# Bias rows and their ones on all 128 array rows, zeros below, and their load behind the first six weight units

## The chip, the cores and the metric

The kernel runs on one core of one Trainium2 chip. The metric is the device time of one execution in microseconds (us); lower is better. The time before is the median of three runs.

## The reference

Two blocks are computed on 256 tokens of width 1024, in float32. The change touches the first one: a conformer convolution with a modulated norm in front, and a squared-relu MLP behind.

```python
def conformer_conv(h, n_seg, w_pw1, b_pw1, w_dw, b_dw, ln_g, ln_b, w_pw2, b_pw2):
    u = h @ w_pw1 + b_pw1
    a, gate = jnp.split(u, 2, axis=-1)
    u = a * jax.nn.sigmoid(gate)
    u = dwconv(u.reshape(B * n_seg, L // n_seg, D), w_dw).reshape(B, L, D) + b_dw
    u = jax.nn.silu(layer_norm(u, ln_g, ln_b))
    return u @ w_pw2 + b_pw2
```

`h` is `rms_norm(x) * (1 + scale) + shift`, and scale and shift are products of `silu(c)` with the weight `w_mod`. The biases in question are `b_pw1` (its two halves, for `a` and for the gate) and `b_pw2`. The second block is two layers of three kinds of attention and a gated MLP; it isn't changed.

## The kernel before

**Weights.** All weights come as one stream of units of up to 128 x 2048 floats (1 MB). SP issues their loads in a fixed order, each into a slot that must be free (`weights`, L510 to L522); six slots serve the first block. The first six units are, in order: a quarter of the scale weights (for VectorE), the first quarter of the first pointwise weights `pw1`, a quarter of the shift weights (for TensorE), then again scale, shift, and the second quarter of `pw1`.

**Splitting.** A product in float32 is made of three passes on TensorE in a faster format. ScalarE writes the high part of a weight unit (L635), VectorE the low part (L1101), and TensorE multiplies high by high, low by high, high by low (`three`, L1713). Activations are split in the same way; their low part for `pw1` is L1225.

**The first product.** `pw1` has two halves of columns, c = 0 and 1, each with four groups of 256 input rows. For each group VectorE needs scale and shift (`group_input`): it makes two dot products with the scale weights (L1168), adds up scale (L1183, L1186) and shift (L1201, from TensorE's column sums L1837), applies them (L1219), writes the low part of the weight unit (L1101, `feed`) and the low part of the activations (L1225). TensorE's order is written out by hand: before group 0 some matmuls on constants that keep it busy (L1896), then for each group both token blocks, with the quarter products of the next shift weights (L1818) between.

**The bias.** The bias rows are added by TensorE. A small table of 48 rows in memory holds each of the three bias vectors twice, in rows 0 to 2 and in rows 32 to 34, zeros elsewhere. It is loaded into the space of `sig` (L555), which the sigmoids take over later. In `bias_rows` VectorE converts its first 35 rows to the faster format into `brows` (L1231), replaces rows 32 to 34 by the remainder of that conversion (L1234), and makes `pick` (L1238): for each vector i a 35 x 128 block with ones in rows i and 32 + i. The matmul `pick[i].T @ brows` then adds vector i to all 128 tokens of a block. There are six pairs of them: four in `pw1_part` (L1860), at the end of each half of the columns and each token block, and two at the start of the second pointwise product (`open_pw2`, L1970). `bias_rows` runs on VectorE right behind group 0:

```python
            for i in range(GROUPS):
                group_input(i)
                if i == 0:
                    bias_rows()
```

**Queues.** On SP the table's load stands fifth, behind `vectors`, the identity and the two halves of `x`, and ahead of the six units; four small tables (L557 to L560) and the next units follow. GpSimd (Pool) fills three constants at the start (L1029 to L1031) and then waits for ScalarE's sums of squares.

Of the kernel before, what the change touches and what calls it, by code (L numbers as in the profile page):

```python
# [14 lines left out]
P = 128  # L15
D = 1024
# [38 lines left out]
EARLY_SLOTS = 6  # L55
# [127 lines left out]
UNITS, STREAM = plan_units()  # L183
# [41 lines left out]
ROWS = ("b_pw2", "b_pw1a", "b_pw1g")  # L225
LOW_ROW = 32
# [11 lines left out]
def build(nc, stream, x, p_t, vectors, rows, rel, consts, dft_tables, taps, tap_bias, out):  # L238

    ctx = ExitStack()  # L240
    with ctx:
# [12 lines left out]
        gh = sb("gh", [P, 5, SEQ], F32R)  # L254
        gl = sb("gl", [P, 5, SEQ], F32R)
# [25 lines left out]
        ident = table[:, C_ID:C_ID + P]  # L281
# [46 lines left out]


        stack_rows = one["sig"][0:STACK_ROWS, :]  # L330
        rows_raw = one["sig"][0:LOW_ROW + len(ROWS), :]
        brows = gh[0:LOW_ROW + len(ROWS)].rearrange("p k m -> p (k m)")[:, 0:D]
        pick = gl[0:LOW_ROW + len(ROWS)].rearrange("p k m -> p (k m)")[:, 0:len(ROWS) * P].rearrange("p (i m) -> p i m", i=len(ROWS))
        rb = one["yb"][0:BUCKETS + 1, 0:HD]
        padded_hot = one["yb"][0:STACK_ROWS, 512:512 + HOT]
        hot = one["yb"][0:BUCKETS + 1, 512:512 + HOT]
# [170 lines left out]
        def _(sp):  # L507
            def weights(units):
                for u in units:
                    old = u["before"]  # L510
                    if old:
                        if old["split"]:

                            sp.wait_ge(S["lo_done"], old["s"] + 1)
                        else:
                            if "d" in old:
                                sp.wait_ge(S["dot_done"], 2 * old["d"] + 2)
                            else:
                                sp.wait_ge(S["mod_used"], copies(old["m"]))
                    n = u["kts"] * u["cols"]  # L520
                    src = stream[u["offset"]:u["offset"] + P * n].rearrange("(p n) -> p n", p=P)
                    sp.dma_start(raw_of(u, n), src).then_inc(landed[u["slot"]], 16)  # L522
# [29 lines left out]
            sp.dma_start(ident, consts[:, C_ID:C_ID + P]).then_inc(S["in_ident"], 16)  # L552
            for b in range(NB):
                sp.dma_start(h[:, b, :], x[b * P:(b + 1) * P, :]).then_inc(S[f"in_x{b}"], 16)
            sp.dma_start(stack_rows, rows["stack"]).then_inc(S["in_rows"], 16)  # L555
            weights(UNITS[0:EARLY_SLOTS])
            sp.dma_start(rb, rel).then_inc(S["in_tables"], 16)  # L557
            sp.dma_start(padded_hot, consts[0:STACK_ROWS, C_HOT:C_HOT + HOT]).then_inc(S["in_tables"], 16)
            sp.dma_start(dft, dft_tables).then_inc(S["in_tables"], 16)
# [467 lines left out]
        @block.gpsimd  # L1027
        def _(pool):
            nc.gpsimd.memset(pow_half[:], -0.5).then_inc(S["init_p"], 1)  # L1029
            nc.gpsimd.memset(neg_ones[:], -1.0).then_inc(S["init_p"], 1)  # L1030
            nc.gpsimd.memset(one["ones"], 1.0).then_inc(S["init_p"], 1)  # L1031
            pool.wait_ge(S["init_p"], 3)

            def rstds(n):
                for b in range(NB):
                    k = 2 * (n % 2) + b
                    pool.wait_ge(S["sumsq"], nval(n, b))
                    nc.gpsimd.tensor_scalar(var[:, k:k + 1], ss[:, k:k + 1], 1.0 / D, EPS, ALU.mult,
                                            ALU.add).then_inc(S["var_done"], 1)
                    pool.wait_ge(S["var_done"], nval(n, b))  # L1040
                    nc.gpsimd.tensor_tensor(rstd[:, k:k + 1], var[:, k:k + 1], pow_half[:, 0:1],
                                            ALU.pow).then_inc(S["rstd_done"], 1)

            rstds(0)

            for b in range(NB):
                pool.wait_ge(S["ln_var"], b + 1)
                nc.gpsimd.tensor_tensor(ln_rstd[:, b:b + 1], ln_var[:, b:b + 1], pow_half[:, 0:1], ALU.pow).then_inc(S["ln_rstd"], 1)
            rstds(1)
            def edge_roots(e, n, *blocks):  # L1050

                for b in blocks or range(NB):
                    if e == 0:
                        pool.wait_ge(S["edge_var"], roots(0, b) - 1)
                        nc.gpsimd.tensor_tensor(rstd[:, b:b + 1], half_var[:, 4 * b:4 * b + 1], pow_half[:, 0:1],
                                                ALU.pow).then_inc(S["edge_rstd"], 1)
                    pool.wait_ge(S["edge_var"], roots(e, b))
                    k, at = 2 * (n % 2) + b, 4 * b + 2 if e == 0 else b
                    nc.gpsimd.tensor_tensor(rstd[:, k:k + 1], half_var[:, at:at + 1], pow_half[:, 0:1],
                                            ALU.pow).then_inc(S["edge_rstd"], 1)  # L1060

            for layer in range(LAYERS):
                n = 3 + 3 * layer
                edge_roots(layer, n, 0)
                if layer == 0:
                    pool.wait_ge(S["in_gain"], 16)
                    for c in range(2):
                        cs = slice(c * CHUNK, (c + 1) * CHUNK)
                        pool.wait_ge(S["edge_h"], edge_value(0, 1, c))
                        nc.gpsimd.tensor_tensor(xs[:, 1, cs], h[:, 1, cs], gain[:, 0, cs], ALU.mult).then_inc(S["edge_f"], 1)  # L1070
                edge_roots(layer, n, 1)
                pool.wait_ge(S["lora_sq"], 4 * layer + 4)
                nc.gpsimd.tensor_scalar(lvar[:, :, 0], lss[:, :, 0], 1.0 / QL, EPS, ALU.mult, ALU.add).then_inc(S["lora_var"], 1)
                nc.gpsimd.tensor_scalar(lvar[:, :, 1], lss[:, :, 1], 1.0 / KVL, EPS, ALU.mult, ALU.add).then_inc(S["lora_var"], 1)
                pool.wait_ge(S["lora_var"], 2 * layer + 2)
                nc.gpsimd.tensor_tensor(lrstd[:].rearrange("p b c -> p (b c)"), lvar[:].rearrange("p b c -> p (b c)"),
                                        pow_half[:], ALU.pow).then_inc(S["lora_rstd"], 1)
                rstds(n + 1)
                rstds(n + 2)
            edge_roots(LAYERS, LAST)  # L1080
# [3 lines left out]
        def _(dve):  # L1084
# [142 lines left out]
            def bias_rows():  # L1227

                n = len(ROWS)
                dve.wait_ge(S["in_rows"], 16)  # L1230
                nc.vector.tensor_copy(brows, rows_raw).then_inc(S["pick_done"], 1)  # L1231
                dve.wait_ge(S["pick_done"], 1)
                low_rows = slice(LOW_ROW, LOW_ROW + n)
                nc.vector.tensor_tensor(brows[low_rows], rows_raw[low_rows], brows[low_rows].bitcast(F32),  # L1234
                                        ALU.subtract).then_inc(S["pick_done"], 1)
                first_ones, second_ones = (ident[0:LOW_ROW + n, c:c + n].rearrange("p (i a) -> p i a", a=1)
                                           .broadcast_to([LOW_ROW + n, n, P]) for c in (0, LOW_ROW))
                nc.vector.tensor_tensor(pick, first_ones, second_ones, ALU.add).then_inc(S["pick_done"], 1)  # L1238

            for i in range(GROUPS):  # L1240
# [1376 lines left out]
```

## Time and profile before

| | us |
|---|---|
| median of three runs | 1011.45 |
| range of the runs | 1011.24 to 1011.48 |
| span of the profiled execution | 1008.9 |
| TensorE busy, share of the span | 982.8, 97% |
| VectorE busy | 625.9, 62% |
| ScalarE busy | 501.2, 50% |
| Pool busy | 29.4, 3% |

The profiled execution's span runs from its first to its last instruction. A run's time also holds what lies around the span: of the profiled execution only the span is given, and the median of the runs is 2.6 us above it. Times in the rows are us from the start of the span; PE is TensorE, PEld its weight loads, DVE VectorE, ACT ScalarE, POOL GpSimd, SPq the queue of SP. `scratch` is the space in which `sig`, the stage and many others lie; `raw` and parts of `scratch` are the slots of weight units.

### The profile page before, as it was taken

Reading aid. Unit: us, or ns where it says so; the run is one execution under the profiler, and the core shown is the slowest. Engines: PE = TensorE matmul, PEld = TensorE weight load, DVE = VectorE, ACT = ScalarE, POOL = GpSimd, SP = SyncE. Lnnn points to the kernel's source line nnn. Section 1 sums busy time; section 2 is a strip of 40 time slices with the busy share of each in tenths; the row PEclk is TensorE's granted clock in tenths of the full one; section 3 lists DMA queues with packets and bytes.
Section 4 is the critical chain, followed back from the end, with each engine's and each line's share of the span. In section 5 each row is a group of like instructions: output and inputs, shape, how many; then the busy total and the mean of one; then the engine's idle time right before and its main releaser. Section 6 shows DMA issues by size and latency. Waiting matters only on the chain.

```text
span 1008.9 us, 13430 instructions
## 1 busy us (share of the span) xinstructions
PE 982.8 (97%) x5588; PEld 833.9 (83%) x5588; DVE 625.9 (62%) x766; ACT 501.2 (50%) x628; POOL 29.4 (3%) x49
## 2 busy tenths in 40 slices
PE   7999999999999999999999999999999999999996
PEld 6665899999988998878888888889987888888885
DVE  5777866564457569765454545763987655555565
ACT  4445465445445447654444344653565544444453
POOL 0000100000002000010000000010000100000010
PEclk9999999999999999999999999999999999999999
DMA  9979747676342633345555556445324455455521
GB/s 336 418 300 351 308 162 278 258 281 253 136 156 112 241 103 120 123 159 209 190 186 189 186 193 216 143 150 188 128 82 168 161 208 204 172 204 172 203 105 42
DMA packets 31222, 196.60 MB, mean 195 GB/s; under 512 B 3891, under 2 KB 5992, under 8 KB 10168
## 3 DMA queue, kind: packets, MB, share of 16 engines
q1 hardware_dynamic: 31162, 195.75, 52.7%
q8 instruction: 44, 0.72, 0.3%
q14 instruction: 16, 0.13, 0.0%
HBM read 194.67 MB, written 2.05 MB: 195 GB/s over the span
## 4 chain that ended last, share of the span: by engine, by line
PE 81%; DVE 11%; issue 3%; DMA 2%; ACT 2%; SPq 0%; POOL 0%; DVEq 0%; POOLq 0%; ACTq 0%
PE ps L1713 59%; PE ps L2069 8%; PE ps L2137 5%; DVE lo L1101 3%; DMA scratch<-stream 2%; ACT hi L635 1%; PE ps L2391 1%; PE ps L2273 1%; DVE scratch L1511 1%; PE ps L1799 1%; PE ps L2164 1%; DVE scratch L1571 1%; DVE scratch L1528 1%; PE ps L1818 0%; PE ps L2294 0%
## 5 line engine op out<-in xcount | busy, mean ns | idle before, releaser
L1101 DVE TENSOR_TENSOR lo<-raw,hi 128x2048 fp32r<-128x2048 f32 (+6 forms) x139 | 309.1, 2227 | 223.8 <-ACT hi L635 223.7
L635 ACT ACTIVATE hi<-raw 128x2048 fp32r<-128x2048 f32 (+3 forms) x139 | 262.0, 1889 | 140.8 <-PE ps L1713 120.7
L1713 PE MATMUL ps<-hi,xh 128*128 128x512 f32 (+2 forms) x708 | 277.9, 393 | 6.3 <-DVE lo L1101 3.1
L1713 PE MATMUL ps<-lo,xh 128*128 128x512 f32 (+2 forms) x708 | 272.2, 384 | 0.0
L1713 PE MATMUL ps<-hi,xl 128*128 128x512 f32 (+2 forms) x708 | 271.9, 384 | 0.0
L1713 PEld LDWEIGHTS ps<-hi,xh 128*128 128x128 f32 x708 | 133.5, 189 | 40.7 <-issue 7.8
L1713 PEld LDWEIGHTS ps<-lo,xh 128*128 128x128 f32 x708 | 133.4, 188 | 25.6
L1713 PEld LDWEIGHTS ps<-hi,xl 128*128 128x128 f32 x708 | 133.5, 189 | 23.1
L1713 PE MATMUL ps<-hi,gh 128*128 128x512 f32 (+2 forms) x308 | 118.5, 385 | 0.0
L1713 PE MATMUL ps<-lo,gh 128*128 128x512 f32 (+2 forms) x308 | 118.1, 384 | 0.0
L1713 PE MATMUL ps<-hi,gl 128*128 128x512 f32 (+2 forms) x308 | 118.1, 383 | 0.0
L1713 PEld LDWEIGHTS ps<-lo,gh 128*128 128x128 f32 x308 | 57.9, 188 | 11.4
L1713 PEld LDWEIGHTS ps<-hi,gh 128*128 128x128 f32 x308 | 57.9, 188 | 10.9
L1713 PEld LDWEIGHTS ps<-hi,gl 128*128 128x128 f32 x308 | 57.9, 188 | 10.8
L2069 PE MATMUL ps<-xh,hi 128*128 128x256 f32 x224 | 63.4, 283 | 0.0
L2069 PE MATMUL ps<-xh,lo 128*128 128x256 f32 x224 | 63.4, 283 | 0.0
L2069 PE MATMUL ps<-xl,hi 128*128 128x256 f32 x224 | 63.4, 283 | 0.0
L2137 PE MATMUL ps<-xh,hi 128*128 128x256 f32 x192 | 55.2, 288 | 0.7 <-DVE lo L1101 0.7
L2137 PE MATMUL ps<-xl,hi 128*128 128x256 f32 x192 | 54.3, 283 | 0.0
L2137 PE MATMUL ps<-xh,lo 128*128 128x256 f32 x192 | 54.3, 283 | 0.0
L975 ACT ACTIVATE scratch<-ps,rstd 128x256 f32<-128x256 f32 x44 | 20.8, 473 | 55.3 <-PE ps L1713 55.3
L991 ACT ACTIVATE gh<-ps 128x256 fp32r<-128x256 f32 x40 | 13.2, 382 | 65.9 <-PE ps L2391 65.9
(275 smaller groups left out, 1161.6 us busy)
## 6 DMA issues: line engine op xcount, KB each, us to landing
raw<-stream SPq DMA_DIRECT2D x142, 1024.0 KB, 4.8
scratch<-stream SPq DMA_DIRECT2D x22, 1024.0 KB, 7.3
raw<-stream SPq DMA_DIRECT2D x4, 1020.0 KB, 4.8
raw<-stream SPq DMA_DIRECT2D x4, 896.0 KB, 5.6
raw<-stream SPq DMA_DIRECT2D x2, 864.0 KB, 4.5
raw<-stream SPq DMA_DIRECT2D x2, 768.0 KB, 4.2
raw<-stream SPq DMA_DIRECT2D x2, 680.0 KB, 6.0
h<-x SPq DMA_DIRECT2D x2, 512.0 KB, 4.7
```

The costliest lines, as they stand in the source:

```text
L635: nc.scalar.activation(hi[:, u["s"] % SPLIT_SLOTS, 0:n], raw_of(u, n), ACT.Copy).then_inc(S["hi_done"], 1)
L975: nc.scalar.activation(silu2[:, b, :], ps[:, gate_bank(j, b), 0:FF_CHUNK], ACT.Silu, scale=scale).then_inc(S["silu_g"], 1)
L991: nc.scalar.activation(dst[:, 0:2, b * P:(b + 1) * P], ps[:, 6 + b, 0:2 * P].rearrange("p (k m) -> p k m", k=2), ACT.Copy).then_inc(S["gh_ ...
L1101: nc.vector.tensor_tensor(lo[:, slot, first:n], raw_of(u, n)[:, first:n], hi[:, slot, first:n].bitcast(F32), ALU.subtract).then_inc(S["lo_ ...
L1511: nc.vector.scalar_tensor_tensor(out=work[b], in0=r[:, k, :], scalar=iw[:, b, head:head + 1], in1=in1, op0=ALU.mult, op1=ALU.add).then_inc ...
L1528: nc.vector.match_replace(work[b], top8[:, b, :], work[b], TAKEN).then_inc(S["topk_step"], 1)
L1571: nc.vector.tensor_scalar(pm[b][:, hh, :], pm[b][:, hh, :], row_inv[:, c:c + 1], None, ALU.mult).then_inc(S["m_norm"], 1)
L1713: ins = nc.tensor.matmul(out, l, r, start=start and i == 0, stop=stop and i == 2, skip_group_check=skip)
L1799: ins = nc.tensor.transpose(ps[:, 4 + 2 * b + k // 4, (k % 4) * P:(k % 4 + 1) * P], xs[:, b, k * P:(k + 1) * P], ident)
L2069: ins = nc.tensor.matmul(out_, w[:, k, cs], a[:, kk, :], start=(kk == 0 and c % 2 == 0 and i == 0), stop=(kk == KT - 1 and i == 2), skip_g ...
L2137: ins = nc.tensor.matmul(ps[:, bank + c // 2, (c % 2) * SEQ:(c % 2 + 1) * SEQ], w[:, k, cs], a[:, kk, :], start=(kk == 0 and c % 2 == 0 an ...
L2164: nc.tensor.matmul(ps[:, t_ // 2, (t_ % 2) * SEQ:(t_ % 2 + 1) * SEQ], w[:, k, cs], a[:, k0 + k, :], start=(k == 0 and t_ % 2 == 0 and i == ...
```

## The change

The table's load moves behind the six weight units and waits for a fourth constant of Pool, which clears the whole of `sig` (128 x 1024 floats). `rows_raw`, `brows` and `pick` get all 128 rows instead of 35: rows 48 to 127 of the table's space hold the zeros that Pool wrote, and `pick` has zeros in all rows but i and 32 + i, as before. The order on VectorE and on TensorE and the number of their instructions stay.

```diff
-        rows_raw = one["sig"][0:LOW_ROW + len(ROWS), :]
-        brows = gh[0:LOW_ROW + len(ROWS)].rearrange("p k m -> p (k m)")[:, 0:D]
-        pick = gl[0:LOW_ROW + len(ROWS)].rearrange("p k m -> p (k m)")[:, 0:len(ROWS) * P].rearrange("p (i m) -> p i m", i=len(ROWS))
+        rows_raw = one["sig"]
+        brows = gh[:].rearrange("p k m -> p (k m)")[:, 0:D]
+        pick = gl[:].rearrange("p k m -> p (k m)")[:, 0:len(ROWS) * P].rearrange("p (i m) -> p i m", i=len(ROWS))
...
+            weights(UNITS[0:EARLY_SLOTS])
+            sp.wait_ge(S["init_p"], 4)
             sp.dma_start(stack_rows, rows["stack"]).then_inc(S["in_rows"], 16)
-            weights(UNITS[0:EARLY_SLOTS])
             sp.dma_start(rb, rel).then_inc(S["in_tables"], 16)
...
             nc.gpsimd.memset(one["ones"], 1.0).then_inc(S["init_p"], 1)
+            nc.gpsimd.memset(one["sig"], 0.0).then_inc(S["init_p"], 1)
             pool.wait_ge(S["init_p"], 3)
...
-                first_ones, second_ones = (ident[0:LOW_ROW + n, c:c + n].rearrange("p (i a) -> p i a", a=1)
-                                           .broadcast_to([LOW_ROW + n, n, P]) for c in (0, LOW_ROW))
+                first_ones, second_ones = (ident[:, c:c + n].rearrange("p (i a) -> p i a", a=1)
+                                           .broadcast_to([P, n, P]) for c in (0, LOW_ROW))
```

## Rows read from the trace of the kernel before

**Rows 1.** The page: its first line, and its part 4 by engine

```profile
span 1008.9 us, 13430 instructions
...
PE 81%; DVE 11%; issue 3%; DMA 2%; ACT 2%; SPq 0%; POOL 0%; DVEq 0%; POOLq 0%; ACTq 0%
```

**Rows 2.** Chain of waits, 0 to 100 us: start, us, what

```profile
5.68 19.52 DMA scratch<-stream
...
25.23 1.93 ACT hi L635
```

**Rows 3.** TensorE in order of time: start, us, instruction, idle before and releaser

```profile
30.22 0.47 PE L1713 MATMUL ps<-hi,xh 128*128 128x512 f32 x1 [1.60 <-DVE xl L1225]
```

**Rows 4.** Loads to landing: the table (DMA issues), then fifth and sixth unit (L522)

```profile
scratch<-row_stack SPq DMA_DIRECT2D x1, 192.0 KB, 5.9
...
L522 SPq DMA_DIRECT2D scratch<-stream x1: 557/557/557, 5.1 to 5.1; - x1
...
DMA to landing us min/median/max: 15.6/15.6/15.6
...
L522 SPq DMA_DIRECT2D scratch<-stream x1: 468/468/468, 5.7 to 5.7; - x1
...
DMA to landing us min/median/max: 19.5/19.5/19.5
```

**Rows 5.** Stretches (last column GB/s); then the instruction queue's transfers, 20.5 to 23

```profile
6.60:8.40 1.80, 1.30 (x12) 1.11 (x10) 0.68 (x1) 0.86 (x2) 0.75 (x2) 1.00 0.94 253
8.40:21.00 12.60, 8.74 (x65) 7.49 (x66) 8.30 (x15) 6.72 (x9) 0.74 (x2) 0.87 1.02 422
21.00:25.20 4.20, 4.20 (x31) 2.85 (x30) 4.09 (x8) 0.38 (x1) 0.00 (x0) 0.97 1.01 313
...
q8 instruction: 1, 0.02, 2.8%
```

**Rows 6.** VectorE in order of time, 18 to 31 us

```profile
19.99 0.68 DVE L1231 CAST gh<-scratch 35x1024 fp32r<-35x1024 f32 x1
...
21.95 0.55 DVE L1238 TENSOR_TENSOR gl<-table 35x384 fp32r<-35x384 f32 x1
22.43 1.21 DVE L1168 SCALAR_TENSOR_TENSOR raw<-raw,scratch 128x1024 f32<-128x1024 f32 x1
...
25.79 0.16 DVE L1201 TENSOR_TENSOR scratch<-ps,scratch 128x2 f32<-128x2 f32 x1 [0.60 <-PE ps L1837]
...
27.18 2.29 DVE L1101 TENSOR_TENSOR lo<-scratch,hi 128x2048 fp32r<-128x2048 f32 x1 [0.38 <-ACT hi L635]
29.39 0.68 DVE L1225 TENSOR_TENSOR xl<-scratch,xh 128x512 fp32r<-128x512 f32 x1
```

**Rows 7.** Stretches: us, busy PE PEld DVE ACT POOL, granted clock, DMA share, GB/s

```profile
311.00:315.00 4.00, 1.86 (x10) 1.54 (x10) 3.83 (x6) 2.67 (x5) 2.26 (x2) 0.97 0.00 0
315.00:318.40 3.40, 3.40 (x16) 3.38 (x15) 2.65 (x2) 0.00 (x0) 0.65 (x2) 0.53 0.82 301
```

**Rows 8.** TensorE in order of time: the first, the second and the last bias pair

```profile
50.27 0.73 PE L1860 MATMUL ps<-gh,gl 35*128 35x512 f32 x2
...
54.60 0.39 PE L1713 MATMUL ps<-lo,xh 128*128 128x512 f32 x1
54.92 0.73 PE L1860 MATMUL ps<-gh,gl 35*128 35x512 f32 x2
...
55.92 0.40 PE L1713 MATMUL ps<-hi,xl 128*128 128x512 f32 x1
56.15 0.39 PE L1713 MATMUL ps<-lo,xh 128*128 128x512 f32 x1
...
99.18 0.73 PE L1970 MATMUL ps<-gh,gl 35*128 35x512 f32 x2
```

**Rows 9.** Pool in order of time: a constant, and its first work behind them

```profile
0.75 0.20 POOL L1030 MEMSET neg_ones<- 128x128 f32 x1
...
6.86 0.19 POOL L1038 TENSOR_SCALAR var<-ss 128x1 f32<-128x1 f32 x1 [5.76 <-ACT xs L648]
```

## The prediction

> **What bounds the kernel now.** I read the page first, then the chain of waits over the first 100 us, then the landings of the first loads, VectorE and TensorE in order of time, and the granted clock. TensorE holds 81% of the chain that ended last, over a span of 1008.9 us [rows 1]: a delay of TensorE is kept to the end unless an idle stretch that doesn't itself follow from TensorE swallows it. The median of the runs shown is 1011.45 us, 2.6 us above the span of the profiled execution; what lies around the span doesn't change, so I add my sum to the median.
>
> The beginning is another matter. There the chain runs through one transfer, the sixth weight unit, issued at 5.68 and waited for until 25.2; ScalarE's high part follows [rows 2], then VectorE's low parts, and TensorE starts the second group of the first pointwise product at 30.22 after 1.60 us idle [rows 3]. So I have to price what decides the 30.22, and what TensorE does between 50 and 100 us.
>
> **The move of the load: what it gives.** The rings give the loads back in the order of issue. The bias table (192 KB) is issued at 2.57 and lands 5.9 later, at 8.5; the fifth unit lands at 5.1 + 15.6 = 20.7 and the sixth at 5.7 + 19.5 = 25.2 [rows 4]. From 8.4 to 21.0 the rings move 422 GB/s, so one unit of 1 MB takes 2.5 us; while the table is written, from 6.6 to 8.4, only 253 [rows 5]. The table thus costs the units behind it its own 197 kB and the (422 - 253) x 1.8 = 304 kB that were not moved: 501 kB / 422 = 1.2 us. The lower bound is its bytes alone, 197/422 = 0.5 us. I take 1.2, since the slow stretch is where the table is. The units then land 1.2 us earlier and the sixth at 24.0. It stays later than the 20.7 - 1.2 + 2.5 = 22.0 that the order alone would give, because from 21.0 to 25.2 the rings move only 313 GB/s, with an instruction load on one ring and small tables behind the unit [rows 5]. TensorE comes to the product, which follows the third unit, some 1.2 us earlier too, and I let the instruction load move along with it.
>
> **The move of the load: what it costs.** VectorE ends the first group's low part and goes to the bias rows at 19.99, with no wait: the table has been there since 8.5. Conversion, subtraction and ones end at 22.43, which is 2.44 us; then come the dot products of group 1 and its low parts [rows 6]. Now the table stands behind six units. It lands after the sixth, 24.0 in my sum, by the 0.5 of its bytes at least and the 1.2 it costs today at most; I take 24.6, near the lower figure because on most rings the table is done while one ring still holds the sixth unit back. Bounds: 22.0 + 0.3 = 22.3 if no ring lags, 25.2 + 0.9 = 26.1 if the units gain nothing.
>
> VectorE reaches this wait at about 18.8 (everything ahead of it follows the earlier units) and stands until 24.6. Queued behind the wait on VectorE are the dot products, the scale and shift of group 1, its low weights and its low activations; TensorE waits for the last of these. From 22.43 to the end of the low activations (29.39 + 0.68 = 30.07) are 7.64 us, of which 0.60 was a wait for TensorE and 0.38 a wait for ScalarE [rows 6]; both have ended long before in the new order, which leaves 6.66. So TensorE starts group 1 at 24.6 + 2.44 + 6.66 + 0.15 (from VectorE's end to TensorE's start) = 33.85 instead of 30.22: **+3.6 us**, between +1.3 (22.3) and +5.1 (26.1). The 1.2 us that the units gain is already in this; nothing else of it survives, because the first group's TensorE work, which starts some 1.2 us earlier, ends in the same wait.
>
> **The clock.** TensorE then stands idle from about 27.4 to 33.9, over 6 us. At 311 to 315 it worked 1.86 of 4.0 us in two bursts with waits between them, and the next 3.4 us were granted 0.53, the lower level of 1.2 GHz [rows 7]. An idle of 6 us is worse than that stretch, so I expect a slow stretch at the restart. A whole one costs half of its 3.4 us, 1.7; part of it falls into the idle time, where it costs nothing, and a second one may follow. I take **+1.0 us**, bounds 0 and 2.
>
> **The matmuls on all rows.** Twelve bias matmuls in six pairs, the first at 50.27, the last at 99.18, each pair in the middle of full-array work [rows 8]. At full clock one 512-column matmul of the product follows the other by 0.23 (55.92 to 56.15). Around the pair at 54.92 the four steps from 54.60 to 55.92 take 1.32 instead of 0.92 [rows 8]: 0.40 us extra going from 128 rows to 35, within the pair, and back. With 128 rows on both operands nothing distinguishes the bias matmul from its neighbours, so three pairs with full-array work on both sides give 3 x 0.4 and the three that have a narrower operation on one side (waves, modes, column quarters) about half, 3 x 0.2: **-1.8 us**. Bounds: 0 if the row count isn't the reason, -2.4 with 0.4 for each. Up to the column sums behind the last pair TensorE's chain has no slack for VectorE to eat, so I count it whole.
>
> **The rest.** Pool's clearing: 128 columns took 0.20, so 1024 take at most 8 x 0.20 = 1.6 us, done before 3 us; Pool's next work comes at 6.86 after 5.76 us idle [rows 9]. Without that cover it would delay the first square roots by its own length. SP's new wait is met when SP comes to it at about 5.7, behind the six units; the tables and four more units queued behind it there wait in the rings or for buffers anyhow. Cost 0. VectorE's three operations get more rows and the same number of columns; a 512-column operation on 128 rows takes 0.68 [rows 6] against 0.55 for 384 on 35, the same for each column: 0, at most 0.1.
>
> Sum: 3.6 + 1.0 - 1.8 = +2.8, that is a span of 1011.7 and a run of **1014.3 us**.
>
> **Rivals.**
> 1. The bias matmuls gain nothing. Each of them lasts as long as its full-array neighbours (0.73 for two, overlapping), so the 0.40 could belong to the change of operands and not of rows, and would stay. Then 1014.3 + 1.8 = 1016.1. Against it: the matmuls of the product change operands all the time, at 0.23. The Trainium skill, "TensorE: Matmul & The Clock Gate", section "LDWEIGHTS (loading the stationary operand)", says that a load of 32 rows takes as long as one of 128; taken as a rule for the pair it gives this rival. Chance 0.12.
> 2. The wait is short. If the instruction load doesn't meet the sixth unit, the table is there at 22.3, the delay is 1.3, the idle time is too short for the clock to fall, and the 1.8 pays for it: 1011.45 + 1.3 - 1.8 = 1011.0. For it: that load hits one ring by chance of timing. Against it: TensorE reaches the product at a fixed place of its program. Chance 0.20.
> 3. Faster: no wait at all, because the table lands before VectorE comes to it. It decides at about 19 to 20 us. Then the units' 1.2 us count, the sixth lands at 24.0, group 1 starts 1.2 earlier, and with the 1.8 the run takes 1008.4. Against it: the landings stand in the order of issue, 2.5 us apart, and six units need 15 us after the input rows. Chance 0.08.
>
> **How the numbers follow.** The forecast keeps 0.60. Its own range is 1011.5 to 1017.1: the bounds of the wait around 3.6 by 1.5 (the outermost together are unlikely), the clock's 0 to 2, the pairs' 0.6 either way. With the rivals, 1010.9 to 1017.2 leaves out rival 3, the upper part of rival 1 and the worst of the wait and the clock together, under 2 in 10. A measurement of this kernel tells about 0.2%, 2.0 us, from no change. Slower by more: nearly all of the forecast and of rival 1, 0.70. Within it: rival 2 and the forecast's lower edge, 0.22. Faster: rival 3, 0.08.
>
> **What would show it.** In the profile of the changed kernel: the table lands between 23.5 and 25.5; VectorE has one idle stretch of 4 to 6 us ahead of the conversion of the bias rows, ended by that transfer; the third to fifth units land 1.2 us earlier; TensorE's wait ahead of group 1 grows from 1.6 to about 6 us, with a granted clock near one half behind it; the step into, within and out of the bias pairs is 0.23 everywhere. I am wrong if VectorE doesn't wait there, if TensorE makes up the delay before 100 us, or if the steps at the pairs stay at 0.33.

## The result, and the profile after

| | before | after |
|---|---|---|
| median (us) | 1011.47 | 1014.09 |
| lowest and highest of 8 runs | 1011.18 to 1012.35 | 1012.86 to 1016.32 |
| span of the profiled execution | 1008.9 | 1010.8 |
| time of that execution | not given | 1012.86 |

The ratio is 1.003, with a 95% interval of 1.0021 to 1.0039: the change makes the kernel slower by 2.6 us, between 2.1 and 3.9. The profiled execution is the fastest of its eight, so its span shows less of the loss (1.9) than the median does. Line numbers are one or two higher than before.

TensorE's share of the chain that ended last is 81% as before, VectorE's 12% instead of 11 [rows 1].

**The landings.** DMA issues of the changed kernel, the bias table's transfer and the time to landing of the sixth unit, as in [rows 4]:

```profile
scratch<-row_stack SPq DMA_DIRECT2D x1, 192.0 KB, 17.6
...
DMA to landing us min/median/max: 16.8/16.8/16.8
```

The sixth unit is issued at 5.2 and lands at 22.0 instead of 25.2; the fifth lands at 19.1 instead of 20.7. The table is issued at 5.67 and lands at 23.28.

**VectorE**, in order of time, as in [rows 6]:

```profile
17.83 0.69 DVE L1227 TENSOR_TENSOR xl<-scratch,xh 128x512 fp32r<-128x512 f32 x1 [0.45 <-ACT xh L705]
23.30 0.70 DVE L1233 CAST gh<-scratch 128x1024 fp32r<-128x1024 f32 x1 [4.78 <-DMA scratch<-row_stack]
...
25.75 1.22 DVE L1170 SCALAR_TENSOR_TENSOR raw<-raw,scratch 128x1024 f32<-128x1024 f32 x1
...
31.55 0.68 DVE L1227 TENSOR_TENSOR xl<-scratch,xh 128x512 fp32r<-128x512 f32 x1
```

One idle stretch of 4.78 us, ended by the table. Conversion, subtraction and ones take 2.45 us (23.30 to 25.75) on all rows, 2.44 on 35: more rows cost VectorE nothing. The low activations of group 1 come 5.80 us after that (25.75 to 31.55).

**TensorE**, in order of time: the starts of groups 1 and 2 of the product, the first bias pair, the second with its neighbours, and the last, as in [rows 3] and [rows 8]:

```profile
32.38 0.76 PE L1715 MATMUL ps<-hi,xh 128*128 128x512 f32 x1 [6.30 <-DVE xl L1227]
...
42.27 0.47 PE L1715 MATMUL ps<-hi,xh 128*128 128x512 f32 x1 [0.31 <-DVE xl L1227]
...
53.65 0.61 PE L1862 MATMUL ps<-gh,gl 128*128 128x512 f32 x2
...
57.86 0.39 PE L1715 MATMUL ps<-lo,xh 128*128 128x512 f32 x1
58.09 0.62 PE L1862 MATMUL ps<-gh,gl 128*128 128x512 f32 x2
58.54 0.39 PE L1715 MATMUL ps<-hi,xh 128*128 128x512 f32 x1
58.77 0.39 PE L1715 MATMUL ps<-hi,xl 128*128 128x512 f32 x1
...
101.10 0.61 PE L1972 MATMUL ps<-gh,gl 128*128 128x512 f32 x2
```

Group 2 in the kernel before:

```profile
38.78 0.47 PE L1713 MATMUL ps<-hi,xh 128*128 128x512 f32 x1 [0.27 <-DVE xl L1225]
```

Group 1 starts 2.16 us later than before (32.38 against 30.22), after 6.30 us idle. Group 2 started at 38.78 before and starts at 42.27: 3.49 later, so 1.33 us were lost between the two. The first bias pair comes 3.38 later, the last 1.92 later. The four steps around the second pair take 0.91 us (57.86 to 58.77), 0.23 each, where they took 1.32 [rows 8].

**Stretches**: us, busy PE PEld DVE ACT POOL, granted clock, DMA share, GB/s, as in [rows 5] and [rows 7]:

```profile
20.80:23.30 2.50, 2.50 (x23) 1.83 (x15) 0.00 (x1) 1.65 (x2) 0.00 (x0) 1.00 1.08 208
28.00:35.20 7.20, 2.82 (x6) 1.82 (x6) 6.67 (x15) 1.09 (x2) 0.00 (x0) 0.54 1.03 418
...
312.60:316.60 4.00, 1.84 (x10) 1.58 (x10) 3.77 (x5) 2.67 (x5) 2.31 (x2) 1.00 0.00 0
316.60:320.00 3.40, 2.61 (x19) 2.13 (x17) 2.70 (x2) 0.61 (x2) 0.59 (x2) 1.00 0.84 296
```

From 28.0 to 35.2 TensorE is granted 0.54. The lower level of 1.2 GHz holds from 28.6 to 35.4 (granted 0.50), so it begins within the idle time and reaches 3.0 us past the start of group 1. The rings move only 208 GB/s around the landings of the sixth unit and the table. The last two rows are for the section on the hardware. What the slow clock takes stands in the chain of waits (start, us, what), at the first six matmuls of group 1 and of group 2:

```profile
32.38 2.90 PE ps L1715 x6
...
42.27 1.63 PE ps L1715 x6
```

2.90 us instead of 1.63: 1.27 of the 1.33 that were lost.

**Pool**, a cleared `sig` and its first work behind it, as in [rows 9]:

```profile
1.04 0.96 POOL L1033 MEMSET scratch<- 128x1024 f32 x1
...
6.73 0.19 POOL L1040 TENSOR_SCALAR var<-ss 128x1 f32<-128x1 f32 x1 [4.74 <-ACT xs L649]
```

The clearing takes 0.96 us and 4.74 us of waiting are left behind it: it costs nothing.

So the loss in this execution is 2.16 (wait) + 1.33 (clock) - 1.88 (rows) = 1.6 us. The 1.88 comes from comparing the same matmuls in both traces: 3.49 us late at group 2, 1.61 late from 137 us on, behind all pairs. The span is 1.9 longer. Of the other 0.3, 0.2 arises between about 660 and 716 us. The kernel with all rows and the load in front loses the same 0.2 there, and a third execution of the changed kernel doesn't, so it isn't shown to belong to the change.

### The profile page after: what moved, and what is told of

Same layout as the page of the kernel before. It is cut to its first block, busy times and chain, and to the rows that moved or that the text cites. A ratio compares the mean times of both kernels' runs of the same rounds, so it can differ in the third digit from the quotient of the medians.

```text
span 1010.8 us, 13431 instructions
## 1 busy us (share of the span) xinstructions
PE 980.4 (97%) x5588; PEld 832.5 (82%) x5588; DVE 625.8 (62%) x766; ACT 501.0 (50%) x628; POOL 30.6 (3%) x50
## 4 chain that ended last, share of the span: by engine, by line
PE 81%; DVE 12%; issue 3%; DMA 2%; ACT 2%; SPq 0%; POOL 0%; DVEq 0%; POOLq 0%; ACTq 0%
PE ps L1715 59%; PE ps L2071 8%; PE ps L2139 5%; DVE lo L1103 3%; DMA scratch<-row_stack 2%; PE ps L2393 1%; PE ps L2275 1%; ACT hi L636 1%; DVE scratch L1513 1%; DVE raw L1170 1%; PE ps L2166 1%; DVE scratch L1573 1%; PE ps L1801 1%; DVE scratch L1530 1%; PE ps L1820 0%
## 5 line engine op out<-in xcount | busy, mean ns | idle before, releaser
L976 ACT ACTIVATE scratch<-ps,rstd 128x256 f32<-128x256 f32 x44 | 20.8, 472 | 55.4 <-PE ps L1715 55.4
```

Of the source, the lines that this page charges most:

```text
L976: nc.scalar.activation(silu2[:, b, :], ps[:, gate_bank(j, b), 0:FF_CHUNK], ACT.Silu, scale=scale).then_inc(S["silu_g"], 1)
```

## The experiments

Ratios are against runs of the kernel before taken beside each experiment, with 95% intervals; its medians there are 1011.25 to 1011.35. The lines come from one execution of each kernel.

### The two halves of the change by themselves

**All rows, the load where it was.** Against the changed kernel:

```diff
-            weights(UNITS[0:EARLY_SLOTS])
             sp.wait_ge(S["init_p"], 4)
             sp.dma_start(stack_rows, rows["stack"]).then_inc(S["in_rows"], 16)
+            weights(UNITS[0:EARLY_SLOTS])
```

> All 128 rows as in the change, but the table's load back ahead of the six units. Theory (three parts: the late table costs a wait, the wait costs clock, the full rows give 1.9 us back): no wait of VectorE at the bias rows, group 1 starts near 30.2 us again, the steps around the bias pairs are 0.23, the run takes 1009.5 us. Rival 'full rows give nothing': 1011.5 us, steps still 0.33. Rival 'the clearing by Pool or SP's wait for it costs': above 1011.5 us.

Measured: 1009.51 (1008.86 to 1011.99, 12 runs) against 1011.33; ratio 0.9983 [0.9975, 0.9992]. TensorE in order of time, group 1 and the second bias pair:

```profile
29.71 0.47 PE L1715 MATMUL ps<-hi,xh 128*128 128x512 f32 x1 [1.12 <-DVE xl L1227]
...
54.46 0.39 PE L1715 MATMUL ps<-lo,xh 128*128 128x512 f32 x1
54.69 0.61 PE L1862 MATMUL ps<-gh,gl 128*128 128x512 f32 x2
55.14 0.39 PE L1715 MATMUL ps<-hi,xh 128*128 128x512 f32 x1
```

Steps of 0.23 and no wait for the table. The rows alone are a gain of 1.8 us, as the prediction's term has it, and neither Pool's clearing nor SP's wait for it eats it. Group 1 starts 0.5 us earlier than before here, because the sixth unit lands at 23.5; group 2 starts at 38.85, no earlier than the 38.78 of before, because ScalarE then waits for the ninth unit until 33.9.

**35 rows, the load behind six units.** Against the kernel before:

```diff
-            sp.dma_start(stack_rows, rows["stack"]).then_inc(S["in_rows"], 16)
             weights(UNITS[0:EARLY_SLOTS])
+            sp.dma_start(stack_rows, rows["stack"]).then_inc(S["in_rows"], 16)
```

> 35 rows and no clearing as in the kernel before, only the table's load behind the six units. Theory: VectorE waits some 4.8 us for the table, group 1 starts at about 32.4 us, the clock falls behind it, and nothing is given back: 1014.1 + 1.9 = 1016.0 us. Rival 'full rows give nothing': 1014.1 us, the same as the change. Rival 'the order is harmless, the full rows cost': 1011.5 us.

Measured: 1016.55 (1014.89 to 1018.36, 6 runs); ratio 1.0049 [1.0037, 1.0062]. VectorE's and TensorE's waits, and the second pair:

```profile
23.28 0.69 DVE L1231 CAST gh<-scratch 35x1024 fp32r<-35x1024 f32 x1 [4.70 <-DMA scratch<-row_stack]
...
32.35 0.77 PE L1713 MATMUL ps<-hi,xh 128*128 128x512 f32 x1 [6.17 <-DVE xl L1225]
...
58.28 0.39 PE L1713 MATMUL ps<-lo,xh 128*128 128x512 f32 x1
58.60 0.73 PE L1860 MATMUL ps<-gh,gl 35*128 35x512 f32 x2
```

The wait is that of the changed kernel to 0.1 us, and the step into the pair is 0.32 again. So the loss belongs to the place of the load (+5.2 us in the medians) and the gain to the rows. The two add up to 3.4 us where the changed kernel has 2.6; the six runs here spread over 3.5 us (and the profiled one lies 1.5 below their median), so the medians don't tell the sizes more closely.

### The clock behind the wait

```diff
                 used(pw1_part(0, i, 1, (0, 1)), None)
+                if i == 0:
+                    keep_busy(24)
```

On the changed kernel: 48 matmuls on constants, as the trace has them, whose result isn't used, fill TensorE's idle time.

> The change with 24 constant matmuls (about 6 us at the full clock) on TensorE behind group 0, in its idle time ahead of group 1; their results are not used. Theory: the wait stays (group 1 at about 32.4 us), but the granted clock stays at 1.0 behind it, and group 2 starts 1.3 us earlier than in the changed kernel's profile (41.0 against 42.27): 1012.3 us, with less spread of the runs. Rival 'the lower clock at the restart costs nothing on the path': 1014.1 us. If the constants run into the end of the wait: up to 0.5 us more.

Measured: 1012.3 (1011.21 to 1016.36, 11 runs); ratio 1.0016 [1.0005, 1.0027]. The stretch from 25, and the one behind the restart:

```profile
25.00:32.60 7.60, 6.65 (x54) 6.28 (x53) 7.39 (x14) 1.09 (x2) 0.00 (x0) 1.00 1.01 419
32.60:38.00 5.40, 5.39 (x35) 3.35 (x36) 3.16 (x9) 2.25 (x3) 0.00 (x0) 1.00 1.02 408
```

TensorE, the starts of groups 1 and 2:

```profile
32.61 0.47 PE L1715 MATMUL ps<-hi,xh 128*128 128x512 f32 x1 [0.95 <-DVE xl L1227]
...
41.16 0.47 PE L1715 MATMUL ps<-hi,xh 128*128 128x512 f32 x1 [0.31 <-DVE xl L1227]
```

The clock stays at 1.00 in this execution; group 1 starts at 32.61, as late as in the changed kernel (32.38), group 2 at 41.16 instead of 42.27. From group 1 to group 2 it is 8.55 us, as in the kernel before (8.56), where the changed kernel took 9.89: that 1.3 is the clock's part, shown by this pair of traces. The medians differ by 1.8, but the runs of the two kernels overlap and that difference alone isn't clear of noise. The smaller spread that I expected didn't come: three of the eleven runs took 1015.1 to 1016.4 at a mean granted clock of 0.994, the other eight 1011.2 to 1013.4 at 0.996 to 0.999. So the filler didn't keep the clock up in every execution; why isn't shown.

### The wait taken away from the other side

**The bias rows later on VectorE.** On the changed kernel, `bias_rows` moves from behind group 0 into group 2, so that VectorE doesn't meet the wait early:

```diff
                 scale_columns(i)
+                if i == 2:
+                    bias_rows()
...
                 group_input(i)
-                if i == 0:
-                    bias_rows()
```

> The change with VectorE's bias rows moved from behind group 0 into group 2, where VectorE waits some 2 us for TensorE's column sums. Theory: no wait for the table, the units' earlier landing now counts, group 1 starts between 27 and 29 us, the full rows give 1.9 us: 1007.0 us (1006 to 1009). Rival 'the earlier units give nothing, another wait takes the place': about 1009.5 us. Rival 'the late bias rows delay group 2 by their 2.4 us': 1010 us or more.

Measured: 1010.06 (1009.48 to 1012.74, 11 runs); ratio 0.9987 [0.9978, 0.9996]. A miss by 3 us. ScalarE's high part of the sixth unit, in order of time:

```profile
24.60 1.92 ACT L636 ACTIVATE hi<-scratch 128x2048 fp32r<-128x2048 f32 x1 [2.51 <-DMA scratch<-stream]
```

and the stretch behind the restart of TensorE:

```profile
29.00:35.80 6.80, 6.21 (x26) 3.70 (x27) 5.43 (x10) 1.38 (x2) 0.00 (x0) 0.51 1.03 418
```

In this execution the sixth unit itself lands at 24.6 instead of 22.0, group 1 starts at 29.59 after 3.13 us idle, and the slow clock stands behind that idle too. This execution took 1011.47, which is 1.4 above the median. The four runs with a mean granted clock of 0.998 still took 1009.5 to 1010.1, so the clock explains only a small part of the miss.

**The same with TensorE kept busy**: that edit and `if i == 0: keep_busy(8)` as above (results unused).

> The late use of the bias rows (bias rows inside group 2, load behind six units, all 128 rows) with 8 constant matmuls on TensorE behind group 0, about 2 us, in its idle time ahead of group 1. Theory (what the late use lost against 1007.0 us is the granted clock, which fell for 6.8 us behind an idle time of 3.1 us): the clock stays at 1.0, six matmuls of the product at the start of group 1 take 1.6 instead of 2.9 us, the run takes 1007.5 us (1006.8 to 1008.5). Rival 'the late bias rows or another wait cost it, not the clock': 1010.1 us as without the constants.

Measured: 1009.29 (1008.37 to 1010.61, 11 runs); ratio 0.9981 [0.9972, 0.9989]. The clock stays at 1.00, but ScalarE now waits for the ninth unit:

```profile
33.57 1.91 ACT L636 ACTIVATE hi<-raw 128x2048 fp32r<-128x2048 f32 x1 [0.87 <-DMA raw<-stream]
```

With the wait and the slow clock both gone the next late thing is the stream of units: the chain of waits runs from the ninth unit through ScalarE and VectorE to group 2, at 38.56 instead of 38.78. A miss by 1.8 us: the 2 us that I had expected on top of the rows' gain aren't there to be had.

**The table behind five units instead of six**, on the changed kernel:

```diff
-            weights(UNITS[0:EARLY_SLOTS])
+            weights(UNITS[0:5])
             sp.wait_ge(S["init_p"], 4)
             sp.dma_start(stack_rows, rows["stack"]).then_inc(S["in_rows"], 16)
+            weights(UNITS[5:EARLY_SLOTS])
```

> The change with the table's load behind five units instead of six. Theory (VectorE's wait for the table sets the start of group 1, and one unit of 1 MB takes 2.5 us): the table lands at about 20.8 us instead of 23.28, VectorE's wait falls from 4.8 to about 2.3 us, group 1 starts near 29.9 us instead of 32.4, TensorE's idle time ahead of it falls below 4 us and the clock costs 0 to 1.3 us: 1009.3 to 1011 us, 1009.9 likely. Rival 'being late at all is what costs, not by how much': 1014.1 us.

Measured: 1010.85 (1010.18 to 1012.34, 11 runs); ratio 0.9997 [0.9988, 1.0006].

```profile
20.92 0.69 DVE L1234 CAST gh<-scratch 128x1024 fp32r<-128x1024 f32 x1 [2.27 <-DMA scratch<-row_stack]
...
30.00 0.47 PE L1716 MATMUL ps<-hi,xh 128*128 128x512 f32 x1 [3.77 <-DVE xl L1228]
```

One unit less in front brings the table 2.4 us earlier, halves VectorE's wait, and takes 3.2 us off the median, inside what was expected: the loss follows the place in the queue.

### How many rows it takes

The all-rows kernel with the load in front, cut to 64 and to 96 rows (in `rows_raw`, `brows`, `pick` and the slices of the identity):

```diff
-        rows_raw = one["sig"]
-        brows = gh[:].rearrange("p k m -> p (k m)")[:, 0:D]
+        rows_raw = one["sig"][0:64, :]
+        brows = gh[0:64].rearrange("p k m -> p (k m)")[:, 0:D]
...
-                first_ones, second_ones = (ident[:, c:c + n].rearrange("p (i a) -> p i a", a=1)
+                first_ones, second_ones = (ident[0:64, c:c + n].rearrange("p (i a) -> p i a", a=1)
```

> The rows alone with the load ahead of the units (as in the run of the rows only), but 64 rows on both operands of the bias matmuls instead of 128. Theory A (what counts is whether the operation spans the whole array; 64 rows are half of it): steps around the pair stay at 0.33, 1011.4 us as before the change. Theory B (any number of rows above 35 helps, or the clearing itself): 1009.5 us.

> As the run with 64 rows, but with 96. Theory A (what counts is whether the operation goes beyond half of the array): steps of 0.23, 1009.5 us as with 128. Theory C (all 128 rows are needed): 1011.4 us.

Measured with 64 rows: 1011.17 (1010.48 to 1012.85, 11 runs); ratio 0.9996 [0.9988, 1.0005]. TensorE around the second pair:

```profile
54.67 0.39 PE L1715 MATMUL ps<-lo,xh 128*128 128x512 f32 x1
54.99 0.73 PE L1862 MATMUL ps<-gh,gl 64*128 64x512 f32 x2
55.65 0.50 PE L1715 MATMUL ps<-hi,xh 128*128 128x512 f32 x1
55.98 0.40 PE L1715 MATMUL ps<-hi,xl 128*128 128x512 f32 x1
```

With 96 rows: 1009.38 (1008.95 to 1010.49, 11 runs); ratio 0.998 [0.9971, 0.9989]:

```profile
55.48 0.39 PE L1715 MATMUL ps<-lo,xh 128*128 128x512 f32 x1
55.70 0.63 PE L1862 MATMUL ps<-gh,gl 96*128 96x512 f32 x2
56.17 0.39 PE L1715 MATMUL ps<-hi,xh 128*128 128x512 f32 x1
```

64 rows keep the steps of 35 (0.32, twice 0.33, 0.33), 96 rows have those of 128. The gain comes in one step between 64 and 96, not in proportion to the rows. The kernel with 64 rows has Pool's clearing and SP's wait as well and gains nothing, so the gain isn't theirs.

### Is there more in the order of the loads?

**All small tables behind nine units**: the late bias rows with TensorE kept busy, bias table and four small tables moved behind the ninth unit, `bias_rows` in group 3:

```diff
             weights(UNITS[0:EARLY_SLOTS])
+            weights(UNITS[EARLY_SLOTS:9])
             sp.wait_ge(S["init_p"], 4)
-            sp.dma_start(stack_rows, rows["stack"]).then_inc(S["in_rows"], 16)
...
             sp.dma_start(padded_taps, taps).then_inc(S["in_tables"], 16)
-            weights(UNITS[EARLY_SLOTS:10])
+            sp.dma_start(stack_rows, rows["stack"]).then_inc(S["in_rows"], 16)
+            weights(UNITS[9:10])
```

> The late use with its constants, and now the bias table and the four small tables behind nine units instead of six, bias rows inside group 3. Theory (in the late use with constants group 2 waits for the ninth unit, which lands at 33.57 us; the tables ahead of it take some 2 us of the rings): the ninth unit lands near 31.5 us, group 2 starts 1 to 1.5 us earlier, 1008.0 us (1007 to 1009). Rival 'the ninth unit isn't the bound, TensorE's own work is': 1009.3 us as before. Rival 'the tables are then late for TensorE's small products in group 1': above 1009.5 us.

Measured: 1009.24 (1008.91 to 1010.55, 11 runs); ratio 0.998 [0.9971, 0.9989]. A miss by 1.2. Two waits come in the place of the one for the ninth unit, for the taps and then for the twelfth unit:

```profile
33.35 0.81 PE L1930 MATMUL ps<-scratch 33*5 33x384 f32 x2 [0.90 <-DMA scratch<-taps]
...
41.99 1.91 ACT L637 ACTIVATE hi<-scratch 128x2048 fp32r<-128x2048 f32 x1 [0.87 <-DMA scratch<-stream]
```

**All rows, bias table in front, the four other tables behind nine units**, against the changed kernel:

```diff
-            weights(UNITS[0:EARLY_SLOTS])
             sp.wait_ge(S["init_p"], 4)
             sp.dma_start(stack_rows, rows["stack"]).then_inc(S["in_rows"], 16)
+            weights(UNITS[0:EARLY_SLOTS])
+            weights(UNITS[EARLY_SLOTS:9])
...
-            weights(UNITS[EARLY_SLOTS:10])
+            weights(UNITS[9:10])
```

> The rows alone (bias table ahead of the units, bias rows behind group 0), with the four small tables behind nine units. Theory: the sixth and the ninth unit both come 1 to 2 us earlier, group 1 starts near 29.2 us, where VectorE's own chain sets it, group 2 follows 0.3 to 1 us earlier than in the rows alone: 1008.8 us (1008 to 1009.5). Rival 'the ninth unit isn't the bound': 1009.5 us.

Measured: 1009.15 (1008.84 to 1010.26, 11 runs); ratio 0.9979 [0.997, 0.9987]. ScalarE, for the twelfth unit:

```profile
42.32 1.91 ACT L637 ACTIVATE hi<-scratch 128x2048 fp32r<-128x2048 f32 x1 [0.86 <-DMA scratch<-stream]
```

Five versions end between 1009.2 and 1009.5: rows alone with 128 or 96, the late bias rows with TensorE kept busy, and these two. All beat the kernel before by about 0.2%; within their intervals they can't be told apart. In the profiles of the last three, and of the rows alone with 128, the chain of waits into the product runs through a unit of the stream (the ninth or the twelfth). That this is what stops the gain there is read from the chains; no run took it away.

### Why the median lies above the profiled execution

The changed kernel itself was profiled twice more, without an edit.

> The changed kernel itself, profiled once more, because its median lies 1.2 above the one execution whose profile I have (span 1010.8). Theory A: what differs between executions is the landing of the bias table, set by whether the instruction load meets the sixth weight unit: then either the table lands near 23.3 again and the span is 1010.5 to 1011.2, or it lands between 24.5 and 26, VectorE's wait is 6 us or more, and the span is longer by nearly that delay, 1012 to 1013.5. Theory B: the landing is 23.3 plus or minus 0.3 in every execution and the span still differs by 1 us or more, so that the difference comes from the granted clock or a later stretch.

> The same as the run before it, one more execution: theory A wants landing and span to move together, about 0.9 to 1 us of span for 1 us of landing; theory B wants the same landing with another span.

Measured: 1015.67 and 1014.36, spans 1013.6 and 1012.3 (the kernel before beside them: 1012.5 in one run, 1 us above its usual median). The first of them, VectorE and TensorE in order of time:

```profile
25.23 0.70 DVE L1233 CAST gh<-scratch 128x1024 fp32r<-128x1024 f32 x1 [5.52 <-DMA scratch<-row_stack]
...
34.31 0.77 PE L1715 MATMUL ps<-hi,xh 128*128 128x512 f32 x1 [7.01 <-DVE xl L1227]
```

In the second of them the same two waits are 5.55 and 7.04.

| execution of the changed kernel | table lands | group 1 | granted 0.50 | group 2 | last pair | span |
|---|---|---|---|---|---|---|
| first profile | 23.3 | 32.38 | 28.6 to 35.4 | 42.27 | 101.10 | 1010.8 |
| second | 25.2 | 34.31 | 32.1 to 38.9 | 44.98 | 103.82 | 1013.6 |
| third | 25.1 | 34.16 | 30.7 to 37.6 | 44.23 | 103.07 | 1012.3 |

The landing moves from one execution to the next and the start of group 1 moves with it, 9.1 us behind it each time. From group 1 to group 2 it is 9.89, 10.67 and 10.07, against 8.56 before: the clock costs 1.3, 2.1 and 1.5. The part of the slow stretch behind the start of group 1 is 3.0, 4.6 and 3.4 us, and half of it is 1.5, 2.3 and 1.7, each 0.2 above that cost: what the clock takes depends on where the stretch ends. The eight runs of the result fit: those with a mean granted clock of 0.994 took 1012.86 and 1013.65, those with 0.991 took 1016.05 and 1016.32. So theory A's link from landing to span holds, roughly: 1.8 later in the third makes 1.5 of span; the second has 1.9 of landing and 0.8 more of slow clock in its 2.8. Its cause of the landing does not: the instruction load comes at 26.5 and 26.75, behind the table. About 1 us of the delay is there from the first unit on, about another 1 arises between the fifth and the sixth. DMA issues of the second execution, the identity, which stands second in the queue:

```profile
table<-consts SPq DMA_DIRECT2D x1, 64.0 KB, 3.0
```

It takes 3.0 us (2.8 in the third, 2.1 in the first), and the first unit lands at 10.2 in both instead of 9.2. A late identity isn't enough for that: with the late bias rows and TensorE kept busy it took 2.7, and the first unit landed at 9.2. Why the rings start later isn't shown.

### What holds up the sixth unit

From the landings of the profiled executions, in us (the instruction load by its quarter of a microsecond):

| kernel | fifth lands | sixth lands | between | instruction load | four small tables |
|---|---|---|---|---|---|
| before | 20.7 | 25.2 | 4.5 | 20.75 | behind six units |
| late bias rows | 19.4 | 24.6 | 5.2 | 19.75 | behind six |
| the same, kept busy | 19.1 | 24.2 | 5.1 | 19.5 | behind six |
| all rows, tables behind nine | 20.5 | 24.2 | 3.7 | 20.5 | behind nine |
| change, three executions | 19.1, 20.3, 20.1 | 22.0, 24.1, 24.1 | 2.9, 3.9, 4.0 | 24.5, 26.5, 26.75 | behind six |
| all rows alone | 20.7 | 23.5 | 2.8 | 24.25 | behind six |
| all tables behind nine | 19.3 | 21.8 | 2.5 | 23.0 | behind nine |
| load behind six, 35 rows | 19.1 | 22.4 | 3.3 | 24.5 | behind six |
| change, idle time filled | 19.3 | 22.6 | 3.3 | 26.25 | behind six |
| 64 and 96 rows alone | 20.3, 22.2 | 23.1, 25.6 | 2.8, 3.4 | 26.75, 27.0 | behind six |

A unit takes 2.5 us at full rate. With neither of the two near it the sixth comes 2.5 behind the fifth, and with the instruction load alone 3.7 (one execution each); with the small tables alone 2.8 to 4.0; with both 4.5 to 5.2. In the changed kernel, the two with late bias rows and the two "behind six" and "filled" the bias table stands behind the sixth unit as a fifth table. What the tables do is seen in the packets from 20.8 to 23.3, first in the changed kernel:

```profile
DMA packets 336, 0.52 MB, mean 208 GB/s; under 512 B 101, under 2 KB 274, under 8 KB 334
```

then in the kernel with all rows and the tables behind nine units:

```profile
DMA packets 141, 1.03 MB, mean 413 GB/s; under 512 B 15, under 2 KB 15, under 8 KB 15
```

More than twice the packets and half the bytes. The prediction named both for the slow stretch, but its rival 2 let the instruction load alone decide; the tables are enough to hold the unit up without it. What sets the time of the instruction load stays open.

## Why the prediction was right

1014.3 was predicted, 1014.09 measured: slower, and by the forecast's own mechanism, not by a rival. That the two agree to 0.2 us is luck, with runs from 1012.9 to 1016.3 and two terms off in opposite directions. Term by term:

- **The units' gain, 1.2 us.** The fifth unit gained 1.6 in the first profile and 0.4 and 0.6 in the others, where the rings started late. The mean, 0.8, lies between the lower bound of 0.5 and the 1.2 taken. TensorE's first group ended 2.5 us earlier in the first profile, not 1.2: the units give 1.6 of that, and the rest goes along with the clock, granted 0.50 at 17.8 to 21.2 us in the kernel before and 1.00 there in the changed one. As the prediction said, nothing of it survives the wait.
- **The table's landing, 24.6.** Measured 23.3, 25.2 and 25.1, mean 24.5, all inside the bounds. The step under it was wrong all the same: "I let the instruction load move along with it", and so the sixth unit was put at 24.0. The instruction load came 4 to 6 us later than before, behind the sixth unit, in all three. In the first execution the unit was there at 22.0 and the table 0.2 below the band of 23.5 to 25.5; in the others small tables and a late start of the rings brought the unit to 24.1. The size was right by luck, for another reason than the one given.
- **From the landing to group 1, 9.25.** Measured 9.1 in all three (32.38 - 23.28 = 9.10). VectorE waited 4.78 to 5.55, within 4 to 6. The wait's price, +3.6, became +2.2, +4.1 and +3.9, with a mean of 3.4.
- **The clock, +1.0.** Right in kind: a granted clock of 0.54 behind a wait of 6.30. It was sized too small: 1.3, 2.1 and 1.5, with a mean of 1.6. The sum took a slow stretch of 3.4 us from [rows 7] and counted part of it; here the lower level holds for 6.8 us in each of the three executions, and in the second it covers the work from 34.3 to 38.9.
- **The rows, -1.8.** Measured -1.88 in the trace, -1.8 between the medians of the all-rows kernel and the one before. The steps are 0.23 beside full-array work, as said, though not everywhere: beside a narrower neighbour they stay longer (from the first pair into the 31-row operation behind it 0.32), which the sum had allowed for with its halves.
- **Pool, SP, VectorE: 0.** The clearing has 4.74 us of cover left, and the three operations of the bias rows take 2.45 instead of 2.44.

The bounds that the range names (1.5, 1 and 0.6) add up to 3.1 either way, not to its 2.8; nothing hangs on that.

**Rival 1** (the rows gain nothing) falls with the all-rows kernel and with the steps. Loads of weights by shape in the kernel before, 50 to 58 us (count, busy us, mean ns):

```profile
L1713 PEld LDWEIGHTS ps<-hi,xh 128*128 128x128 f32 x8 | 1.5, 187 | 1.4 <-issue 1.1
L1860 PEld LDWEIGHTS ps<-gh,gl 35*128 35x128 f32 x4 | 0.6, 184 | 0.7 <-issue 0.7
```

The loads of the second pair in order of time, in the kernel before and in the changed one:

```profile
54.92 0.29 PEld L1860 LDWEIGHTS ps<-gh,gl 35*128 35x128 f32 x2 [0.35 <-issue]
...
57.87 0.41 PEld L1862 LDWEIGHTS ps<-gh,gl 128*128 128x128 f32 x2
```

A load of 35 rows takes 184 ns, one of 128 rows 187. So the rule of the Trainium skill ("TensorE: Matmul & The Clock Gate", section "LDWEIGHTS (loading the stationary operand)") that few rows load no faster than 128, agrees with the trace for the load itself; it doesn't carry over to the pair, whose cost lies in the steps. What differs is when the load begins. With 128 rows it begins together with the matmul ahead of the pair (57.87 and 57.86) and is over when its own starts. With 35 rows it begins 0.32 us after the matmul ahead (54.92 and 54.60), together with its own, and the next load of 128 rows is late in the same way. With 64 rows it is as with 35 (54.99 and 54.67), with 96 as with 128 (both 55.48). A rule that may bear on them is on another page: the Trainium skill, "TensorEngine Tiling (Array Packing)", section "Key Properties", says that changing the tiling mode drains TensorE, and its section "Available Configurations" has modes of 128, 64 and 32 rows. The runs agree in where the step falls (35 and 64 rows dear, 96 and 128 not); that a mode is what changes, none of them shows.

**Rival 2** (a short wait) had its condition in all three executions: the instruction load didn't meet the sixth unit. The prediction's argument against it, "TensorE reaches the product at a fixed place of its program", fell. It still didn't happen, because the table landed at 23.3 at the earliest, not at 22.3, and the clock fell. **Rival 3** (no wait) would have needed the table at 20; even behind five units it landed at 20.9 and was waited for. Its price fails too: with the late bias rows and TensorE kept busy there is no wait for the table, and group 2 starts 0.2 us earlier than before, not 1.2.

The sum of the first profile, +1.6, is below the +2.8 predicted; of the second and third the same terms give 4.1 + 2.1 - 1.9 = 4.3 and 3.9 + 1.5 - 1.9 = 3.5. Their spans are 4.7 and 3.4 above that of the kernel before's profile, and 3.3 and 2.0 above the one run of it beside them (span 1010.3). The mean of the three sums is 3.1. The forecast of 2.8 and the 2.6 of the medians lie within that spread.

## What to carry to other kernels

A narrow matmul in the middle of full-array work can cost more by its neighbourhood than by its columns: padded with zeros past 64 rows it cost 0.1 us per step less here, 0.4 a pair in full-array work, and the padding was free. A small table whose reader stands in an in-order queue belongs in front of bulk loads, or its reader has to move back with it; here the 0.4 to 1.6 us that the units gained cost 5 us at the reader and at the clock behind it. And before a term is read off one trace of the beginning of a kernel, take two or three: here the same transfer landed 1.9 us apart.

## What the runs showed of the hardware that I had not expected

- The cost of the narrow pair doesn't fall with the rows: 64 rows cost what 35 cost, 96 nothing (steps of 0.33 and 0.23). With 35 and 64 rows the pair's weights begin to load 0.32 us behind the start of the matmul ahead, with 96 and 128 together with it.
- The fall of the granted clock isn't fixed by the program. Of the three executions of the changed kernel the second was granted 0.50 from 318.8 to 322.2 us, the others 1.00 throughout that stage. At 312.6 to 316.6 TensorE of the changed kernel worked 1.84 of 4.0 us and kept 1.00, where the kernel before worked 1.86 of 4.0 and fell to 0.53 behind it [rows 7]. The matmuls' distance between the two traces was the same to 0.15 us ahead of that stretch and behind it, so the slow clock cost next to nothing there.
- The small tables (577 KB in five transfers, 385 KB of it in the four) hold the rings at 208 to 234 GB/s at 20.8 to 23.3 in the three executions of the changed kernel, against 413 without them.
- The instruction load came at 19.5 to 27 us in different profiles of nearly the same program, and where it met the sixth unit without the tables that unit came 3.7 us behind the fifth instead of 2.5 (one execution).
